# Softmax sums from the value product of a causal attention: exponentials as the stationary operand, latent values with a column of ones as the moving one

### What does this kernel compute?

```python
D_MODEL, BATCH, SEQ, N_HEADS, NOPE_DIM, ROPE_DIM, V_DIM, KV_LORA = 1024, 2, 8192, 4, 128, 64, 128, 128

    h = rms_norm(x, g_in)
    proj = h @ w_in
    ...
    c_q, c_kv, k_pe, z_a, cb, cc, cx, z_c = jnp.split(proj, splits, axis=-1)
    q = (rms_norm(c_q, g_cq) @ w_uq).reshape(B, S, N_HEADS, QK_DIM)
    kv = (rms_norm(c_kv, g_ckv) @ w_ukv).reshape(B, S, N_HEADS, NOPE_DIM + V_DIM)
    k_nope, v = kv[..., :NOPE_DIM], kv[..., NOPE_DIM:]
    ...
    o_attn = causal_block_attention(q, k, v).reshape(B, S, ATTN_WIDTH)
    y_attn = rms_norm(o_attn * jax.nn.silu(z_a), g_oa)
    ...
    x = x + jnp.concatenate([y_attn, y_conv], axis=-1) @ w_o
    gate = jax.nn.sigmoid(rms_norm(x, g_pl) @ w_plg)
    return x + gate * (p_i @ w_pl)

def one_block(args):
    qb, bi = args
    s = jnp.einsum('bqhd,bkhd->bhqk', qb, k, preferred_element_type=jnp.float32) * scale
    ...
    pr = jax.nn.softmax(s, axis=-1).astype(v.dtype)
    return jnp.einsum('bhqk,bkhd->bqhd', pr, v)
```

### Which lines change?

Per tile, four matmuls (fewer at the diagonal) take the place of one: 128 queries of `pt` are the stationary operand and `Vp` with a column of ones, 129 columns, moves; the result has queries on the partitions, latent values in columns 0 to 127 and the sum of the exponentials in column 128. Two banks (`oa`, `ob`) hold two query blocks each. `racc`, its adds, the f32 matmul with ones and the inverse on ScalarE are gone; at a head's end VectorE takes reciprocals and multiplies them in, TensorE transposes the four blocks, VectorE copies them to `OTb`, and `w_uv` follows as before. The planner's table of work is changed to match (an exponential of n/512 columns goes from 0.26 + 0.43n to 0.16 + 0.43n there); its constants `REST` and `LAG` stay.

```diff
-        "oe": [{ACT: 0.6, DVE: 0.69}, {PE: 1.1}, {ACT: 0.6, PE: 0.22}, {ACT: 0.64}, {DVE: 0.45}, {DVE: 0.69}],
+        "oe": [{DVE: 0.55}, {DVE: 0.55}, {PE: 0.3}, {DVE: 0.42}, {PE: 0.25}, {DVE: 0.69}],
...
-        "v": [{}],
-        "r": [{}]}
+        "v": [{}, {}]}
...
-    if kind not in ("s", "e", "v", "r"):
+    if kind == "v":
+        return {PE: 0.057 * columns_in(m, block_of(m, it), st)}
+    if kind not in ("s", "e"):
         return WORK[kind][st]
     n = (512 - c0_of(m, block_of(m, it))) / 512.0
-    return {"s": {PE: 0.44 * n}, "e": {ACT: 0.26 + 0.43 * n}, "v": {PE: 0.22 * n}, "r": {DVE: 0.3 + 1.04 * n}}[kind]
+    return {"s": {PE: 0.44 * n}, "e": {ACT: 0.16 + 0.43 * n}}[kind]
...
         if was >= 0:
-            after((("v", window_of(was), was), 0), (("r", window_of(was), was - was % 2), 0))
+            after((("v", window_of(was), was), 1))
...
-    elif kind == "r":
-        after((("k", m, b) if block_of(m, b) >= 16 * m else ("e", m, b + 1), 0))
-        h = head_of(m, b)
-        if block_of(m, b) == 0:
-            after((("oe", m, h - 2), RS) if h >= 2 else (("oe", m - 1, h + 2), RS))
-    elif kind == "oe" and st == 0:
-        after((("v", m, tile_no(m, b, key_blocks(m) - 1)), 0), (("r", m, tile_no(m, b, key_blocks(m) - 2)), 0))
-    elif kind == "oe" and st == 4 and b == 0:
+    elif kind == "oe" and st < 2:
+        after((("v", m, last_with(m, b, st)), st))
...
-    racc = [A("racc%d" % i, [128, 2, 512], F32) for i in range(2)]
+    On = [A("On%d" % i, [128, 4, 128], BF16) for i in range(2)]
+    rsum = [A("rsum%d" % i, [128, 4], F32) for i in range(2)]
...
             elif kind == "v":
                 h, kb = head_of(a, b), block_of(a, b)
-                c0 = c0_of(a, kb)
+                use = ("oa", "ob")[st]
                 if kb == 0:
-                    evacuated(pe, "OT", a, h)
-                if kb >= 16 * a:
-                    pe.wait_ge(*on("pm", a, b - b % 2))
-                else:
-                    pe.wait_ge(*on("pt", a, b))
-                pe.matmul(bank("OT", a, h)[:, c0:512], lhsT=Vp[:, kb, :], rhs=pt[:, b % NPT, c0:512], start=kb == 0,
-                          stop=kb == key_blocks(a) - 1).then_inc(*sig("pv", a, b))
-            elif kind == "oe" and st == 1:
-                evacuated(pe, "rs", a, b)
-                pe.wait_ge(*on("rtot", a, b))
-                pe.matmul(bank("rs", a, b)[:, :], lhsT=ones_f[:], rhs=racc[b % 2][:, 0, :], start=True,
-                          stop=True).then_inc(*sig("rs", a, b))
+                    evacuated(pe, use, a, h)
+                if st == 0:
+                    if kb >= 16 * a:
+                        pe.wait_ge(*on("pm", a, b - b % 2))
+                    else:
+                        pe.wait_ge(*on("pt", a, b))
+                ins = None
+                for q in range(max(2 * st, c0_of(a, kb) // 128), 2 * st + 2):
+                    ins = pe.matmul(bank(use, a, h)[:, 256 * (q % 2):256 * (q % 2) + 129],
+                                    lhsT=pt[:, b % NPT, 128 * q:128 * q + 128], rhs=Vp[:, kb, 0:129],
+                                    start=kb == 0 and q % 2 == 0, stop=b == last_with(a, h, st))
+                if b == last_with(a, h, st) and st == 0:
+                    ins.then_inc(*sig("oa_v", a, h))
+                elif st == 1:
+                    ins.then_inc(*sig("pv", a, b))
             elif kind == "oe" and st == 2:
+                evacuated(pe, "tro", a, b)
+                pe.wait_ge(*on("ob_n", a, b))
+                for q in range(4):
+                    ins = pe.transpose(out=bankb("tro", a, b)[:, q, :], in_=On[b % 2][:, q, :], identity=idb[:])
+                ins.then_inc(*sig("tro", a, b))
+            elif kind == "oe" and st == 4:
...
                     act.wait_ge(*on("pv", ma, was))
-                    act.wait_ge(*on("racc", ma, was - was % 2))
                 act.activation(out=pt[:, b % NPT, c0:512], in_=bank("S", a, b)[:, c0:512], func=AF.Exp,
                                scale=rstdk[:, kb, h:h + 1], bias=0.0).then_inc(*sig("pt", a, b))
-            elif kind == "oe" and st == 0:
-                act.wait_ge(*on("pv", a, tile_no(a, b, key_blocks(a) - 1)))
-                if a or b >= 2:
-                    act.wait_ge(*on("uv", *((a, b - 2) if b >= 2 else (a - 1, b + 2))))
-                act.copy(out=OTb[b % 2][:], in_=bank("OT", a, b)[:, :]).then_inc(*sig("OTb", a, b))
-            elif kind == "oe" and st == 2:
-                act.wait_ge(*on("rs", a, b))
-                if b:
-                    act.wait_ge(*on("o1", a, b - 1))
-                elif a:
-                    act.wait_ge(*on("yaT", a - 1, 3))
-                act.activation(out=ry[:], in_=bank("rs", a, b)[:, :], func=AF.Ln, scale=1.0,
-                               bias=0.0).then_inc(*sig("lnr", a, b))
-            elif kind == "oe" and st == 3:
-                act.wait_ge(*on("lnr", a, b))
-                act.activation(out=ry[:], in_=ry[:], func=AF.Exp, scale=-1.0, bias=0.0).then_inc(
-                    *sig("rinv", a, b))
...
-                    tt(Vp[:, 4 * a:4 * a + 4, :], cst[gp][:, :, 0:128], bc(rcx[:], 2, 128), ALU.mult).then_inc(
+                    dve.memset(Vp[:, 4 * a:4 * a + 4, 128:VW], 1.0)
+                    tt(Vp[:, 4 * a:4 * a + 4, 0:128], cst[gp][:, :, 0:128], bc(rcx[:], 2, 128), ALU.mult).then_inc(
...
-            elif kind == "r":
-                h, kb = head_of(a, b), block_of(a, b)
-                c0 = c0_of(a, kb)
-                sums, two = racc[h % 2], pt[:, b % NPT:b % NPT + 2, c0:512]
-                if kb >= 16 * a:
-                    dve.wait_ge(*on("pm", a, b))
+            elif kind == "oe" and st < 2:
+                use, half = ("oa", "ob")[st], slice(2 * st, 2 * st + 2)
+                sums = rsum[b % 2][:, half]
+                o4 = bank(use, a, b)[:, :].rearrange("p (a b) -> p a b", a=2)
+                if st == 0:
+                    dve.wait_ge(*on("oa_v", a, b))
+                    if a or b >= 2:
+                        dve.wait_ge(*on("tro", *((a, b - 2) if b >= 2 else (a - 1, b + 2))))
                 else:
-                    dve.wait_ge(*on("pt", a, b + 1))
-                if kb == 0:
-                    if a or h >= 2:
-                        dve.wait_ge(*on("rs", *((a, h - 2) if h >= 2 else (a - 1, h + 2))))
-                    dve.tensor_copy(out=sums[:], in_=two).then_inc(*sig("racc", a, b))
-                else:
-                    dve.wait_ge(*on("racc", a, b - 2))
-                    tt(sums[:, :, c0:512], sums[:, :, c0:512], two, ALU.add).then_inc(*sig("racc", a, b))
-            elif kind == "oe" and st == 0:
-                dve.wait_ge(*on("racc", a, tile_no(a, b, key_blocks(a) - 2)))
-                tt(racc[b % 2][:, 0, :], racc[b % 2][:, 0, :], racc[b % 2][:, 1, :], ALU.add).then_inc(
-                    *sig("rtot", a, b))
-            elif kind == "oe" and st == 4:
+                    dve.wait_ge(*on("pv", a, last_with(a, b, 1)))
+                dve.reciprocal(out=sums, in_=o4[:, :, 128]).then_inc(*sig(use + "_r", a, b))
+                dve.wait_ge(*on(use + "_r", a, b))
+                tt(On[b % 2][:, half, :], o4[:, :, 0:128], bc(sums, 2, 128), ALU.mult).then_inc(
+                    *sig(use + "_n", a, b))
+            elif kind == "oe" and st == 3:
+                dve.wait_ge(*on("tro", a, b))
+                if a or b >= 2:
+                    dve.wait_ge(*on("uv", *((a, b - 2) if b >= 2 else (a - 1, b + 2))))
+                dve.tensor_copy(out=OTb[b % 2][:].rearrange("p (a b) -> p a b", a=4),
+                                in_=bankb("tro", a, b)[:, 0:4, :]).then_inc(*sig("OTb", a, b))
+            elif kind == "oe" and st == 5:
                 dve.wait_ge(*on("uv", a, b))
-                dve.wait_ge(*on("rinv", a, b))
-                tt(yo[:, b, :], bank("uv", a, b)[:, :], ry[:], ALU.mult).then_inc(*sig("o1", a, b))
-            elif kind == "oe" and st == 5:
-                dve.wait_ge(*on("o1", a, b))
-                tt(yo[:, b, :], yo[:, b, :], sza[:, a, b, :], ALU.mult).then_inc(*sig("yo", a, b))
+                tt(yo[:, b, :], bank("uv", a, b)[:, :], sza[:, a, b, :], ALU.mult).then_inc(*sig("yo", a, b))
```

More of the change, by code:

```diff
@@ L30 @@
           "kv_sum_v": ("ssx", "ssc", "r2", "ssc2", "rcx"),
-          "epi_root_a": ("lnr", "rinv", "lnya", "ry", "lnb", "rb2"),
+          "epi_root_a": ("lnya", "ry", "lnb", "rb2"),
           "epi_gate_a": ("eg1", "eg2", "eg"),
           "rope_p": ("krg", "krx", "krb", "krh", "krd"),
+          "on_v": ("oa_r", "oa_n", "ob_r", "ob_n", "OTb", "yo"),
           "taps_v": ("uu1", "uu2", "ze", "g1", "gT"),
@@ L113, in window_of, with columns_in, last_with @@
     return max(m for m in range(NM) if FIRST_TILE[m] <= it)
+def columns_in(m, kb, half):
+    return max(0, 2 * half + 2 - max(2 * half, c0_of(m, kb) // 128))
+def last_with(m, h, half):
+    return tile_no(m, h, 16 * m + (8 * half + 7))
 def starts_head(m, it):
@@ L196 @@
```

(69 more changed lines are left out.)

### Where does the old version spend its time?

One profiled execution on the slowest core, in us unless ns is written; L12 is line 12 of the kernel. 1 busy time (PEld: TensorE's weight loads), 2 busy tenths in 40 slices (PEclk: granted clock), 3 DMA queues, 4 the chain that ended last, 5 costly groups with the idle time before them and its releaser, 6 DMA issues.

```text
span 954.3 us, 20438 instructions; the slowest of 8 cores (950.7 to 954.3 us)
## 1 busy us (share of the span) xinstructions
PE 839.3 (88%) x5145; PEld 456.8 (48%) x5228; DVE 765.6 (80%) x986; ACT 719.8 (75%) x1380; POOL 253.7 (27%) x283
## 2 busy tenths in 40 slices
PE   1769998998967887799988999999899999999986
PEld 1335665553555653655544455444444444444433
DVE  2856795848776998999898989998898776867886
ACT  3464769656756868799998989999896786877746
POOL 3000000000074782654553263530404001100300
PEclk9889999998998999899999999999999999999999
DMA  9982030034083431222250000008300024052112
GB/s 214 187 175 77 1 91 1 2 67 67 1 134 61 73 60 31 46 46 46 46 133 2 1 2 1 2 1 146 65 1 1 2 79 111 23 166 89 56 45 89
DMA packets 16526, 58.27 MB, mean 61 GB/s; under 512 B 2464, under 2 KB 2592, under 8 KB 13472
## 3 DMA queue, kind: packets, MB, share of 16 engines
q0 software_dynamic: 5328, 29.13, 18.5%
q1 hardware_dynamic: 11088, 27.83, 9.3%
HBM read 77.70 MB, written 8.39 MB: 90 GB/s over the span
## 4 chain that ended last, share of the span: by engine, by line
PE 61%; ACT 12%; issue 11%; DVE 10%; POOL 3%; DMA 1%; SPq 1%; ACTq 1%; DVEq 0%; POOLq 0%
PE bk L1018 9%; PE bk L1020 9%; PE bk L1031 9%; PE bk L871 8%; PE bk L882 5%; DVE racc L1328 5%; PE bk L1060 5%; ACT pt L1274 3%; PE bk L976 3%; PE bk L1087 3%; POOL pt L1631 2%; PE bk L977 2%; PE bk L990 1%; DMA wukv_f<-w_ukv 1%; PE bk L1036 1%
## 5 line engine op out<-in xcount | busy, mean ns | idle before, releaser
L1274 ACT ACTIVATE pt<-bk,rstdk 128x512 bf16<-128x512 f32 (+3 forms) x640 | 366.7, 635 | 51.8 <-DVE racc L1328 20.6
L1328 DVE TENSOR_TENSOR racc<-racc,pt 128x1024 f32<-128x1024 f32 (+3 forms) x304 | 349.3, 1149 | 42.2 <-ACT pt L1274 16.9
L1018 PE MATMUL bk<-QpT,KcT 128*128 128x512 bf16 (+3 forms) x617 | 211.8, 347 | 19.0 <-ACT pt L1274 12.6
L1020 PE MATMUL bk<-QrT,KrT 128*128 128x512 bf16 (+3 forms) x634 | 218.2, 349 | 3.0 <-ACT pt L1274 1.6
L1631 POOL TENSOR_TENSOR pt<-pt,maskb 128x256 bf16<-128x256 bf16 x128 | 140.7, 1111 | 232.7 <-ACT pt L1274 232.5
L1031 PE MATMUL bk<-pt,Vp 128*128 128x512 bf16 (+3 forms) x619 | 182.7, 348 | 9.6 <-POOL pt L1631 8.7
L1018 PEld LDWEIGHTS bk<-QpT,KcT 128*128 128x128 bf16 x640 | 62.2, 97 | 104.3 <-issue 67.1
L1031 PEld LDWEIGHTS bk<-pt,Vp 128*128 128x128 bf16 x640 | 61.4, 98 | 70.8 <-issue 16.0
L976 PE MATMUL bk<-w_kv,xk 128*128 128x192 bf16 x512 | 81.3, 255 | 2.2 <-ACT cst L1225 0.9
L1020 PEld LDWEIGHTS bk<-QrT,KrT 128*128 128x128 bf16 x640 | 62.6, 98 | 42.3 <-issue 4.5
L977 PE MATMUL bk<-xk 128*128 128x128 bf16 x512 | 79.8, 226 | 0.0
(11 more groups left out here) (185 smaller groups left out, 1376.8 us busy)
## 6 DMA issues: line engine op xcount, KB each, us to landing
xk<-x_kvT POOLq DMA_DIRECT2D x16, 1024.0 KB, 10.2
xo<-x_ownT SPq DMA_DIRECT2D x32, 260.0 KB, 4.4
outT<-outst SPq DMA_DIRECT2D x32, 256.0 KB, 2.0
x<-x_resT SPq DMA_DIRECT2D x3, 2048.0 KB, 10.6
s_w_o<-w_o POOLq DMA_DIRECT2D x1, 2048.0 KB, 16.7
s_w_plg<-w_plg POOLq DMA_DIRECT2D x1, 2048.0 KB, 29.2
x1z<-x_resT SPq DMA_DIRECT2D x1, 1536.0 KB, 9.9
posq_i<-pos_own SPq DMA_DIRECT2D x1, 1024.0 KB, 11.9
```

The lines of the kernel that those rows point to most:

```text
L1018: pe.matmul(ps[:, c0:512], lhsT=KcT[:, kb * 128:(kb + 1) * 128], rhs=QpT[a][:, h, c0:512], start=True, stop=False)
L1020: pe.matmul(ps[:, c0:512], lhsT=KrT[:, kb * 128:(kb + 1) * 128], rhs=QrT[a][:, h, c0:512], start=False, stop=True).then_inc(*sig("s", a, b))
L1274: act.activation(out=pt[:, b % NPT, c0:512], in_=bank("S", a, b)[:, c0:512], func=AF.Exp, scale=rstdk[:, kb, h:h + 1], bias=0.0).then_inc( ...
L1328: return dve.tensor_tensor(out=out_, in0=a, in1=b, op=op)
```

### How long did it take before?

| | |
|---|---|
| time, median of 3 runs | 957.66 us (957.01 to 958.74) |
| the profiled execution's own span | 954.3 us (slowest core; all cores 950.7 to 954.3) |
| TensorE matmul busy | 839.3 us, 88% |
| VectorE busy | 765.6 us, 80% |
| ScalarE busy | 719.8 us, 75% |
| GpSimd busy | 253.7 us, 27% |
| granted TensorE clock, mean of the die | 0.972 and 0.973 |
| exponentials (L1274) | 366.7 us in 640 instructions |
| running sums (L1328, out `racc`) | 349.3 us in 304 instructions |
| value products (L1031) | 182.7 us of busy time in 619 recorded matmuls |

### Faster or slower?

Change in run time: +3.6%.

The changed kernel takes 991.48 us (median of 4 runs, 991.34 to 993.65), the kernel before beside it 957.97 us: a ratio of 1.0356, 95% interval 1.0341 to 1.0372, so 33.5 us slower.

The account below looks back on a forecast made before the run. TensorE was to become the only limit, with ScalarE's exponentials close behind. About 15 us between 480 and 840 us, perhaps 10 before and a few from the last outputs made 28 us of gain: 930 us, range 906 to 956.

Parts of the forecast that it names:

- VectorE stops being a limit: In the attention: removing the running sums takes away more than half of VectorE's work between 480 and 840 us.
- The 2.8 us: Between 480 and 840 us: the exponentials' wait for the running sums, which the change takes away.
- Four 128-column matmuls with their weight loads cost TensorE 5 us more than one of 512: Value product: some 0.01 us more a tile, 5 us over 544 full tiles' worth.
- The gain is TensorE's slack, 28 us: In the attention: the gain is TensorE's slack, not VectorE's 349 us; 28 us in all.
- 15 of the 27 us between 480 and 840 us: In that stretch TensorE idles 19 us and f32 matmuls take 8; about 15 of these 27 are gained.
- 10 earlier: Attention before 480 us, less full than the later stretch, gives perhaps 10 us of gain.
- a few at the end: The last outputs give a few us of the gain.
- The size: Whole kernel: 28 us gained, 930 us predicted, range 906 to 956.
- close behind TensorE: In the attention: TensorE becomes the only limit, with ScalarE's exponentials close behind, though ScalarE loses 30 us in all.
- The way to the other side: the four loads cannot be hidden, 973 us: Value product: 0.30 us a tile instead of 0.22, 43 us more on TensorE, near 973 us; slower given 0.10.

### Why was the prediction wrong, step by step?

The main cause first. The change made the kernel 33.5 us slower (957.97 to 991.48 us) because the planner, run anew on the changed table, put the value product of tile b-8 behind the score product of tile b+1 in TensorE's order, for 433 of 631 tiles instead of 27. With a ring of 8 buffers for the exponentials and three banks for the scores this closes a loop over both engines: the exponential of tile b-2, the score product of tile b+1 that needs its bank, the value product of tile b-8 behind it, and the exponential of tile b that needs that product's buffer. It takes 1.63 us for two tiles instead of the 1.32 that TensorE needs for them. The exponentials wait 86.2 us for the value product, against 13.5 in the kernel before. Two runs show it from two sides: with 12 buffers in place of 8 and every instruction's place kept the kernel took 938.45 us, and with the ring of 8 kept and only the value products moved ahead of the score products on TensorE it took 946.41 us.

- *VectorE stops being a limit.* Right: its busy time fell by 354 us, and no wait of an exponential for the running sum is left. (The 2.8 us that the prediction gave for these waits between 480 and 840 us are those of the full tiles alone; with the cut tiles they were 9.7.) But a limit taken away is worth something only if the order lets the others close up.
- *Four 128-column matmuls with their weight loads cost TensorE 5 us more than one of 512.* Right within the noise. Within a group the starts lie 56 ns apart. With 12 buffers and the values as the stationary operand again (two matmuls of 256 columns a tile, no sums made and so no division by them) the kernel took 933.59 us against 938.45, 4.9 us less.
- *The gain is TensorE's slack, 28 us: 15 of the 27 us between 480 and 840 us, 10 earlier, a few at the end.* This is the step that failed. It summed up busy times of engines and took for granted that the new order would be as good as the old one, so the cost of the order was put at nothing. The runs showed it to be 53 us (991.48 against 938.45 us with 12 buffers and the same order), more than the gain. TensorE did not lose slack: summed over the recorded starts, the distance between the last value matmul of a tile and the next score matmul exceeds what the columns need by 76 us in the changed kernel and by 17 us with 12 buffers and the same order. That difference, 59 us, is about the 57 us between their spans (992.1 and 934.8 us).
- *The size, with the loop cut.* Also too high. With 12 buffers the kernel is 19.5 us faster than the kernel before, and the kernel before with 10 buffers gains 2 to 3 us, so some 17 us are the change's own, if two more buffers would have given it nothing further; with 8 buffers and the products moved it is 11 us. Of the terms, the "10 earlier" came with the other sign. In the median of the cores, from the first exponential to the first of the third window, at 483 us in the kernel before, it took 203 us and with 12 buffers takes 216. From there to the last exponential it is 385 us against 410, and from there to the end 50 against 59. Products of other windows run in between and may have moved from one stretch to another, so why the first stretch grew stays open. ScalarE, which the prediction put close behind TensorE, is not what holds the full tiles back: its exponentials can start 0.58 us apart, and around 600 us they started 0.66 us apart with the new form and 0.65 with the old one, as TensorE's products did.
- *The way to the other side: the four loads cannot be hidden, 973 us.* The direction came, the mechanism did not: the loads are hidden. The true way was to be seen in the diff: the condition of an exponential in the planner lost its running sum, its cost in the planner fell from 0.26 + 0.43 n to 0.16 + 0.43 n, and the planner's constants stayed. The planner then holds a full exponential for 0.54 us (0.59 times its factor 0.92) and before for 0.63, where the traces have 0.58 between the starts of two in a row and 0.69 from start to end. With that number put back alone, and the order planned anew, the kernel took 949.72 us, 42 us less. That a planner to which an exponential is cheap lets the exponentials run to the end of the ring, and puts a value product off until the ring is full, is argued from its code and fits the counts (433 tiles with the number changed, 225 with it put back). It was not shown step by step, nor why 225 are left; in the kernel before, the same number leaves 19 such tiles in the planned order, so the number does it only together with the rest of the change.

"Perfetto Trace Analysis" in the Trainium skill (Optimization Strategy) says that a gap which repeats on the engine that should be full can mean too few buffers for the next tile. Here the trace agrees, with the gap of about 0.3 us once in two tiles; but with the products moved the same 8 buffers gave 946.41 us, 8 us from the 938.45 of 12 buffers, so what was short was mainly the time at which a buffer comes free.

The granted clock has no part in it: it was 1.00 between 480 and 840 us in both kernels.

### What carries over to other kernels?

Where one fixed order for all engines is planned from a table, a change of the work is also a change of the order, and the order can cost more than the work saves: before summing engine times, list for the new order which instruction frees each buffer and what stands ahead of it on its engine. A ring of n buffers is only as long as the distance at which its reader is placed; look for a loop (here exponential, score product, value product, exponential) and divide its length by the tiles that it advances. To tell an order that is bad from work that is dear, keep the order and lengthen the ring, or keep the ring and move the one instruction.

### What did the runs show of the hardware?

A weight load for every 128-column matmul is hidden here even where the weights are freshly made exponentials: four such matmuls with 129 columns start 56 ns apart, 0.22 us in all, beside 0.22 us for one of 512 columns, at a granted clock of 1.00. "TensorE: Matmul & The Clock Gate" in the Trainium skill (Back-to-back issue gap) gives about 81 ns a matmul for pairs of load and matmul at 128 columns and 131 ns at 512; these traces have 56 and 216 ns in such a stream, which is what the same section gives for a single isolated matmul, and the measurement decides.

GpSimd's masks got faster without being touched: the same 128 multiplications took 1111 ns each on average while VectorE added the running sums, and 690 ns after. The shortest are alike, as the masks' line shows for the kernel before and for the changed one (minimum, median, maximum in ns):

```profile
L1631 POOL TENSOR_TENSOR pt<-pt,maskb x128: 657/1112/1704, 281.9 to 895.8; 128x256 bf16<-128x256 bf16 x128
```

```profile
L1633 POOL TENSOR_TENSOR pt<-pt,maskb x128: 656/668/1647, 285.1 to 942.8; 128x256 bf16<-128x256 bf16 x128
```

The "GPSIMD Engine Reference" in the Trainium skill (Specifications) says that GpSimd shares its interfaces to SBUF with VectorE and meets contention with instructions that read two inputs there, as the running sums do; the trace agrees, with 1112 ns against 668 in the median. Within the kernel before it agrees too: the 23 masks beside which no running sum was being added took 671 ns in the median, the 50 with such an add beside them for over 1 us took 1388. What this is worth in time was not isolated; the value products' waits for a mask fell from 8.7 us to 1.1.
